# A position transform taken out of its own stage and set between the matmuls of attention, with its sine tables made in the input projection

**Profile.** The page is one execution under the profiler, slowest core; times in us unless marked ns, Lnnn a source line. Parts: engine busy times, 40 slices in busy tenths (PEclk is TensorE's granted clock), DMA queues, the critical chain, the costliest instruction groups (busy, mean ns, idle before and its releaser), DMA issues. The chain is left out here.

```text
span 2534.0 us, 50757 instructions; the slowest of 8 cores (2517.3 to 2534.0 us)
## 1 busy us (share of the span) xinstructions
PE 2331.6 (92%) x20476; PEld 1631.6 (64%) x20752; DVE 1208.4 (48%) x1864; ACT 1619.3 (64%) x2012; POOL 337.0 (13%) x333
## 2 busy tenths in 40 slices
PE   4999799999999999999856489999999999999998
PEld 2444477777777777777634267676858585858585
DVE  3665122223322222223275557575848484848484
ACT  3444399999999999999845544343535252525352
POOL 2000000000100000000000022131313131313131
PEclk9999899999999999999968589999999999999999
DMA  8222322222232111100065623333424151515241
GB/s 165 84 85 76 24 33 33 32 36 34 33 37 33 27 27 26 27 22 10 2 181 146 160 92 109 125 117 110 141 95 156 66 176 51 184 67 171 71 150 50
DMA packets 142887, 206.75 MB, mean 82 GB/s; under 512 B 77200, under 2 KB 102416, under 8 KB 141456
## 3 DMA queue, kind: packets, MB, share of 16 engines
q1 hardware_dynamic: 91600, 179.89, 22.9%
q0 software_dynamic: 51056, 23.60, 7.8%
HBM read 197.68 MB, written 46.66 MB: 96 GB/s over the span
## 5 line engine op out<-in xcount | busy, mean ns | idle before, releaser
L482 ACT ACTIVATE Eb<-p 128x1024 bf16<-128x1024 f32 x1024 | 953.3, 1074 | 6.8 <-PE p L433 2.9
L452 PEld LDWEIGHTS p<-VA,Eb 128*128 128x128 bf16 x8192 | 546.7, 98 | 229.0 <-issue 10.0
L452 PE MATMUL p<-VA,Eb 128*128 128x129 bf16 x8192 | 641.8, 221 | 4.4 <-ACT Eb L482 0.3
L926 PE MATMUL p<-mixT,wup 128*128 128x257 bf16 x5632 | 624.7, 273 | 12.3 <-DMA wup<-wup_s 6.5
L926 PEld LDWEIGHTS p<-mixT,wup 128*128 128x128 bf16 x5632 | 544.8, 97 | 92.6 <-issue 14.3
L962 ACT ACTIVATE tgv<-p,wcv 128x512 f32<-128x512 f32 x352 | 273.3, 776 | 251.7 <-PE p L926 251.7
L901 PE MATMUL p<-Wdn,aT 128*128 128x512 bf16 x1376 | 306.5, 379 | 1.7
L1017 DVE SCALAR_TENSOR_TENSOR tgv<-p,wcv,tgv 128x512 f32<-128x512 f32 x352 | 264.1, 750 | 91.4 <-ACT tgv L962 91.4
L874 POOL TENSOR_TENSOR aT<-tgv 128x512 bf16<-128x512 f32 x176 | 223.7, 1271 | 421.8 <-DVE tgv L1018 421.8
L1018 DVE SCALAR_TENSOR_TENSOR tgv<-p,wcv,tgv 128x512 f32<-128x512 f32 x352 | 264.4, 751 | 12.5
L427 PE MATMUL p<-QB,KT 128*128 128x512 bf16 x819 | 252.3, 382 | 5.8 <-ACT Eb L482 0.2
(11 more groups left out here) (141 smaller groups left out, 1704.5 us busy)
## 6 DMA issues: line engine op xcount, KB each, us to landing
wup<-wup_s SPq DMA_DIRECT2D x176, 512.0 KB, 3.5
xt<-x SPq DMA_DIRECT2D x32, 512.0 KB, 3.9
x<-x SPq DMA_DIRECT2D x32, 512.0 KB, 4.5
y<-x SPq DMA_DIRECT2D x32, 512.0 KB, 2.6
wup_s<-w_up POOLq DMA_DIRECT2D x16, 704.0 KB, 8.0
QB<-q_s SPq DMA_DIRECT2D x128, 64.0 KB, 2.2
y_s<-Yb SPq DMA_DIRECT2D x64, 128.0 KB, 1.7
Y<-y_s SPq DMA_DIRECT2D x16, 512.0 KB, 13.7
```

The lines of the kernel that those rows point to most:

```text
L452: ins = e.matmul(bank(n, g)[:, k * 129:(k + 1) * 129], lhsT=Eb[:, si % NE, c, j * 128:(j + 1) * 128], rhs=VA[:, kt, h, :], start=(kt == 0 ...
L482: ins = e.activation(out=Eb[:, si % NE, :, :].rearrange("p c n -> p (c n)"), in_=ps[:, 0:1024], func=AF.Exp, scale=0.125)
L926: ins = e.matmul(pp[:, 255 + half * 257:512 + half * 257], lhsT=wup[n % NW][:, gv, kc, :], rhs=mixT[:, kc, col:col + 257], start=(kc == 0) ...
```

**Timings so far.**

| what | us |
|---|---|
| three runs, median (lowest to highest) | 2539.49 (2532.38 to 2563.87) |
| the profiled execution, its own time | 2535.49 |
| its span, first to last instruction, slowest core | 2534.0 |
| spans of the eight cores | 2517.3 to 2534.0 |

**Task.**

```python
h = rmsnorm(x, g_mix[l]);  z = h @ w_in[l]            # 1024 -> 2048: q, k, v, u
s = einsum('bqhcd,bkhcd->bhcqk', q, k) * scale - slopes * dist
p = softmax(s);  a = p[:, :, 0] - lam * p[:, :, 1];  o_da = a @ v     # all keys, no mask
o_da = rmsnorm(o_da, g_subln[l]) * (1.0 - lambda_init)
f = jnp.fft.fft2(u, axes=(1, 3), norm="ortho").real   # over 4096 positions and 128 channels
o_ft = einsum('bsgc,gcd->bsgd', f, w_ft)
x = x + concatenate([o_da, o_ft]) @ w_out[l]
h = rmsnorm(x, g_ffn[l]);  gate, val = dwconv(h @ w_up[l])
x = x + (silu(gate) * val) @ w_down[l];  y = rmsnorm(x, g_final)
```

**Change tried.** The Fourier stage is gone as a block of its own. What it did stands in the two stages ahead:

- In the projection, VectorE makes the phases (`transform_preparations` at tile 0, `phases` at tiles 3 to 14: 64 of 128x128 and 8 of 128x1024), ScalarE the sines at tile 0 and, two at a time, at tiles 6, 9, 12 and 15, in the half of `VA` that is not yet written; SP stores the table to DRAM (`mb_s`). TensorE does the merge with w_ft at tile 0. ScalarE's sum of squares writes its elementwise result into `xn` and no longer into a tile of its own.
- In attention, SP loads the table back into `mix[:, 2:4]` at the head of the stage. In blocks 0 to 21 the fourth bank is used for up to seven things in turn: `step_z` at steps 5, 13 and 22, `step_y` at 9, 16 and 26, `turn` at 19. In blocks 22 to 29 there are `step_t` at 5, 10, 15 and 23. Each use waits until VectorE has taken the one before out of the bank; all are taken out by VectorE, in the order of `evict`.
- The keys of head 0 lie in the place of w_out, those of head 1 in the place of four tiles of x (and later of the transform's reloaded rows). w_out is loaded in block 28, four tiles of x in block 30. w_down is loaded at the head of the last stage, `gfin` behind it, with a semaphore of its own that `final_norm(0)` waits for.

The diff, cut to its core:

```diff
+                            if t == 0:
+                                for half in range(2):
+                                    e.wait_ge(s_prep, 5 + half)
+                                    e.activation(out=WC[:, half * 128:(half + 1) * 128], in_=ci2[:, half, :], func=AF.Sin, ...)
...
+                            if 6 <= t < 18 and t % 3 == 0:
+                                c = t // 3 - 2
+                                for i in range(2):
+                                    e.wait_ge(s_ph, 2 * c + i + 1)
+                                    if c >= 1 and i == 0:
+                                        e.wait_ge(s_mbst, 16 * c)
+                                    e.activation(out=MBst[:, i * 1024:(i + 1) * 1024], in_=PH[i].rearrange("p b n -> p (b n)"), func=AF.Sin, scale=SC4096, bias=nbias[:, 0:1]).then_inc(s_MB, 1)
...
+                    def phases(t):
+                        for o in range(6 * (t - 3), 6 * (t - 2)):
+                            c, i = divmod(o, 9)
...
+                            if i < 8:
+                                e.scalar_tensor_tensor(out=PH[c % 2][:, i, :], in0=kp, scalar=row[:, 8 * c + i:8 * c + i + 1], in1=offt, op0=ALU.mult, op1=ALU.add).then_inc(s_phs, 1)
+                            else:
+                                e.wait_ge(s_phs, 11 + 8 * (c + 1))
+                                e.tensor_single_scalar(out=PH[c % 2], in_=PH[c % 2], scalar=4095, op=ALU.bitwise_and).then_inc(s_ph, 1)
...
+                def uses_of(n):
+                    if n < 22:
+                        u = [(s0, "z", 3 * n + i) for i, s0 in enumerate((5, 13, 22)) if 3 * n + i < 64]
+                        u += [(s0, "y", 3 * n + i) for i, s0 in enumerate((9, 16, 26)) if 3 * n + i < 64]
+                    elif n < 30:
+                        u = [(s0, "t", 4 * (n - 22) + i) for i, s0 in enumerate((5, 10, 15, 23))]
...
+                    if n >= 1:
+                        u.append((19, "turn", n - 1))
...
+                    for a in range(2):
+                        e.dma_start(out=mix[:, 2 + a, :], in_=mb_s[:, a * 4096:(a + 1) * 4096]).then_inc(s_mbl, 16)
...
+                    def step_y(n, b):
+                        if b == 0:
+                            e.wait_ge(s_mbl, 32)
+                        e.matmul(bank(n, 3), lhsT=MB[:, b // 32, b % 32, :], rhs=Zb[b % 2][:], start=True, stop=True).then_inc(s_y, 1)
...
+                        for i, (s0, kind, u) in enumerate(uses[n]):
+                            if s0 == kt:
+                                if i >= 1:
+                                    e.wait_ge(*use_evicted(*uses[n][i - 1][1:]))
+                                elif n >= 1:
+                                    e.wait_ge(s_oev, 3 * n)
...
                         if n >= 1:
                             combine(n - 1)
+                            if rest[0][1] != "turn":
+                                evict(n, *rest[0][1:])
+                                rest = rest[1:]
                             if n + 1 < NBK:
                                 e.wait_ge(s_qk, NT * n)
                                 bias_q(e, n + 1)
                             normalize(n - 1)
+                        for _, kind, u in rest:
+                            evict(n, kind, u)
...
-                e.wait_ge(s_gf, 32)
+                e.wait_ge(s_gf, 16)
```

More of the change, by code:

```diff
@@ L54, in build_program @@
     q_s = nc.dram_tensor("q_s", [NH, 8, 128, 512], BF16).ap()
+    mb_s = nc.dram_tensor("mb_s", [128, 64 * 128], BF16).ap()
     with ExitStack() as st:
@@ L167, in a_sync @@
                             store_q((t - 10) // 4, 3)
+                        if 10 <= t < 22 and t % 3 == 1:
+                            c = (t - 10) // 3
+                            e.wait_ge(s_MB, 2 * c + 2)
+                            e.dma_start(out=mb_s[:, c * 2048:(c + 1) * 2048], in_=MBst).then_inc(s_mbst, 16)
                     for sp in (NSP - 2, NSP - 1):
@@ L215, in a_tensor @@
                                     ins.then_inc(s_proj, 1)
+                            if t == 0:
+                                e.wait_ge(s_sin, 2)
+                                e.wait_ge(s_wfs, 16)
+                                for g in range(4):
+                                    for ri in range(2):
+                                        c0 = (512 if g < 2 else 1536) + g % 2 * 256 + ri * 128
+                                        ins = e.matmul(p8[:, c0:c0 + 128], lhsT=WC[:, ri * 128:(ri + 1) * 128], rhs=wfs[:, g, :], start=True, stop=True)
+                                ins.then_inc(s_gp, 1)
                             if sp < NSP:
@@ L332, in a_vector @@
                                 scaled(t + 1)
+                            if t == 0:
+                                transform_preparations()
+                                e.wait_ge(s_gp, 1)
+                                for i in range(2):
+                                    e.tensor_scalar(out=G[:, 2 * i:2 * i + 2, :].rearrange("p g n -> p (g n)"), in0=p8[:, 512 + 1024 * i:1024 + 1024 * i], scalar1=FT_NORM, scalar2=None, op0=ALU.mult).then_inc(s_G, 1)
                             if sp < NSP:
                                 position_tables(t)
+                            if 3 <= t < 15:
+                                phases(t)
                             if sp > 0:
@@ L388, in bank, with use_evicted @@
                     return pq[:, b0:b0 + 512]
+                def uses_of(n):
[4 more added lines that the diff above has]
+                        u = [(s0, "t", 4 * (n - 22) + i) for i, s0 in enumerate((5, 10, 15, 23))]
+                    else:
+                        u = []
+                    if n >= 1:
+                        u.append((19, "turn", n - 1))
+                    return sorted(u)
+                uses = [uses_of(n) for n in range(len(blocks))]
+                def use_evicted(kind, i):
+                    return {"z": s_zev, "y": s_yev, "t": s_fev, "turn": s_mix}[kind], i + 1
                 def b_sync(e):
@@ L455, in av, with step_z, step_t @@
                         ins.then_inc(s_av, 1)
+                    def step_z(n, b):
+                        ps = bank(n, 3)
+                        for g in range(4):
+                            for ri in range(2):
+                                ins = e.matmul(ps[ri * 64:(ri + 1) * 64, g * 128:(g + 1) * 128], lhsT=mix[:, 4 + g, b:S_LEN:64], rhs=G[:, g, ri * 128:(ri + 1) * 128], start=(g == 0), stop=(g == 3))
+                        ins.then_inc(s_z, 1)
+                    def step_y(n, b):
+                        if b == 0:
+                            e.wait_ge(s_mbl, 32)
+                        e.matmul(bank(n, 3), lhsT=MB[:, b // 32, b % 32, :], rhs=Zb[b % 2][:], start=True, stop=True).then_inc(s_y, 1)
+                    def step_t(n, m):
+                        q, g = divmod(m, 4)
+                        if g == 0:
+                            e.wait_ge(s_y2[q % 2], 32 * (q // 2 + 1))
+                        for k in range(YC):
+                            ins = e.matmul(bank(n, 3)[:, k * 64:(k + 1) * 64], lhsT=Y2[:, q % 2, k, g * 128:(g + 1) * 128], rhs=T2[:], start=(k == 0), stop=(k == YC - 1))
+                        ins.then_inc(s_f, 1)
                     def turn(m):
@@ L470, in b_tensor @@
                         av(si)
-                        if kt == 20 and n >= 1:
-                            turn(n - 1)
+                        for i, (s0, kind, u) in enumerate(uses[n]):
[4 more added lines that the diff above has]
+                                    e.wait_ge(s_oev, 3 * n)
+                                if kind == "z":
+                                    step_z(n, u)
+                                elif kind == "y":
+                                    step_y(n, u)
+                                elif kind == "t":
+                                    step_t(n, u)
+                                else:
+                                    turn(u)
                     turn(NBK - 1)
@@ L744, in build_program @@
-        with ExitStack() as ph:
-            NX1 = 7
             NW = 4
@@ L757, in build_program @@
             ssF = sb("ssF", [128, 8], F32, ph)
-            s_gf = sem("f_gf")
-            s_x = [sem("f_xin%d" % i) for i in range(NX1)]
+            s_gf, s_gfin = sem("f_gf"), sem("f_gfin")
+            s_x = s_x1in
             s_y = [sem("f_y%d" % i) for i in range(NX1)]
@@ L831, in f_sync @@
                 load_wup(2)
-                e.dma_start(out=gfin[:], in_=gfin_d.partition_broadcast(128)).then_inc(s_gf, 16)
+                e.wait_ge(s_wdnc, 16 * 11)
+                for i in range(0, NCH, 11):
+                    e.dma_start(out=Wdn[:, i:i + 11, :], in_=wdn_s[i * 128:(i + 11) * 128, :].rearrange("(i p) n -> p i n", p=128)).then_inc(s_wd, 16)
+                e.dma_start(out=gfin[:], in_=gfin_d.partition_broadcast(128)).then_inc(s_gfin, 16)
                 for b in range(NB):
```

378 lines of the change are left out of this document (169 added, 209 removed).

**Effect.** Faster: a run takes 3.2% less time than it did.

| | before | changed |
|---|---|---|
| median of the runs, us | 2537.65 | 2460.55 |
| the profiled execution, us | 2535.49 | 2458.6 |
| spans of the eight cores, us | 2517.3 to 2534.0 | 2439.8 to 2457.1 |

The ratio of changed to before is 0.968, with a 95% interval of 0.963 to 0.974; it leaves out one of the four runs of the changed kernel, 2811.5 us, in which the cores of one die had a granted clock of 0.83 in place of 0.98. The forecast was 2440 us: the sign and most of the steps hold, the gain came out 20 us smaller.

What follows compares the result with a forecast made beforehand. Attention was taken as bound by ScalarE, TensorE right behind; the Fourier stage as a serial piece. -156 + 44 + 20 + 5 - 11 = -98 from 2535.5 gave 2437.5, with half the offset to the median 2440 us; range 2405 to 2480.

Steps and rivals of the forecast that it cites:

- The Fourier stage, -156: Stage between projection and attention: it goes entirely, -156 us, nothing left outside the two stages ahead.
- the head of the last stage, -11: Ahead of the MLP: the residual add no longer waits for the second gain vector, -11 us (bounds -5, -13).
- The wait for the table, +20: Attention block 0: step_y waits 17.5 us for the table, plus 3 for half-clock steps; bounds 0 and 30.
- The matmuls in attention, +44: TensorE in attention: z, y and t add 59.5 us, less 15 of free time; bounds 10 and 87.
- VectorE in attention, at nothing: Bank evictions in attention: VectorE takes them out in time, so waits for them cost nothing.
- The tables in the projection, +5: Projection: VectorE's phases 1 us, ScalarE's sines 3, w_ft's weights 1; bounds 0 and 18.
- a sign that I had named for being wrong: Projection: tiles of more than 8 us would show the prediction wrong.
- The drain: ScalarE in the projection: by the skill's 1.38 us per table switch, the sum would be 5.5 us more.
- VectorE becomes the bound of the projection: Rival, projection: VectorE's added work costs +18 in place of +5, total 2453 us; chance 0.12.
- The table was late: Answers the rival of a table in time for block 0: no 20 us stall, total 2420 us; chance 0.12.
- attention swallowed nothing: Answers the rival that attention's spare time swallows the matmuls: +0 in place of +44, 2396 us; chance 0.08.
- the slower case: Rival, attention: strided weight loads do not overlap, 153 us in place of 44, total 2549 us; chance 0.04.

Runs made afterwards that it cites:

- before_gfin: Kernel before, VectorE waiting only for the first gain vector at the last stage's head; first output to first up projection 45.6 us, against 56.1.
- table_first: Changed kernel with the sine table's two loads issued ahead of the convolution's weights; 2442.3 us, 0.966 of before; block 0 33.65 us.
- no_phases: Changed kernel without VectorE's 64 phases and 8 maskings, two memsets instead; tile 5 to tile 16 took 92.0 us, against 97.3.
- no_switch: Changed kernel with the projection's eight large sines made plain copies, so ScalarE keeps its table; tile 5 to tile 16 took 88.0 us, against 97.3.
- repair_b: Changed kernel with table loaded first, sines moved into ScalarE's wait, position tables later, lambda within block 0, query stores ahead of x loads; 2412.5 us, 0.954 of before.
- repair_c: As repair_b, with w_ft loaded behind the fourth tile of x and merged at tile 3; 2411.1 us, 0.951 of before.
- z_spread: Changed kernel with each step_z's eight matmuls set one at a time behind score matmuls; 2598.7 us, 1.025 of before.
- z_contig: Changed kernel with z's weights read from 64 adjacent positions, without the stride; attention blocks 1 to 21 took 31.39 us each, against 32.24.

**Why the prediction was right or wrong.**

- **The Fourier stage, -156, and the head of the last stage, -11.** Right: the two are one stretch, 224.4 to 56.7 us, -167.7. before_gfin shows the second part alone.
- **The wait for the table, +20.** Right in mechanism: table_first gave back 17.5. Block 0 grew by 19.9, of which 2.3 are its own z and y, so the term is 17.6: a wait of 15.4 in the mean against 17.5 worked out, and 2.2 for steps at half the clock where I had 3. That the slowest core's 17.29 lies so near is luck in part. There the convolution's second load landed 24.5 us behind the first exponential (338.6 - 314.1) where I had 20.6 (316.9 - 296.3), and the table was there 6.3 us later (344.9) in place of 9.7; the two misses cancel.
- **The matmuls in attention, +44.** The mechanism was right, and so was y (0.22, forecast 0.22); t was 0.24 for 0.30. The 0.5 us free per block was not measured by itself; the sum closes with it. The term mis-sized is z: 0.76 us in place of 0.56, 64 x 0.20 = 13 us (0.74 and 12 us by the median). I put "about 0.12 on top" of a pace of 0.44 because only the first strided load seemed to stand alone. It is made up otherwise: 0.28 once per z, and 0.48 for the matmuls. If the stride's 0.29 all belongs to the matmuls, the rest is 0.19 for eight of 128 columns, half the turn's pace of 0.055 each; that would fit two of them running at once on 64 columns each, which no run tested. The stage came to +55.3.
- **VectorE in attention, at nothing.** Right: TensorE shows no wait for an eviction of z, y or t worth a row; the one long wait behind the first exponential is for the table.
- **The tables in the projection, +5.** This step failed: +17.5, at the edge of its bound, and a sign that I had named for being wrong came: from tile 5 to 16 a tile takes 97.3 / 11 = 8.8 us, over the 8 named. "A table load of 1.28 us and 2.0 us of sines" left out the way back: each group of sines costs two loads, and the second stands ahead of the logarithm that VectorE, and the next tile, wait for. And the 1 us "charged" for VectorE's 22 us of phases rested on its six long waits for staging tiles as spare time. They are not spare: they end when a store lands, the store stands behind a load of x, and that load goes out only when VectorE has normed a tile. Work put ahead of the norm moves the end of the wait along with it. no_phases puts VectorE's part at 5.3 us, no_switch ScalarE's at 9.3, repair_b shows that all but 2.3 of the 14.0 us can be had back (85.6 against 83.3), and repair_c gives the load and merge of w_ft 3 to 4 us where I had 1.
- **The drain.** The Trainium skill, "ScalarE: Activation LUTs", section "What ACT_TABLE_LOAD costs", adds some 1.38 us of drain to each switch. Here the load began 0.20 us behind the root's last instruction, and the sine 0.02 behind the load: the trace does not show that drain, and the measurement decides. Double loads, not drains, are ScalarE's part of what the stretch lost.
- **The rivals.** "VectorE becomes the bound of the projection" had the price (+18) and a third of the cause. The table was late, attention swallowed nothing, and strided loads do overlap within a z, so the slower case did not come; z_spread is what it looks like where they don't.

Sum: -167.7 + 55.3 + 17.6 + 17.5 - 1.8 = -79.1 against -98. The projection and z make up the difference.

**What to carry to other kernels.**

Before a wait of an engine is counted as room, follow what ends it: if that is started by the engine's own next result, work put ahead only moves it. A function from another table on ScalarE costs two loads, and the second falls on whoever uses the old table next; let it fall into a wait on purpose. Matmuls with narrow, strided weights, like those of a z, belong together in one piece rather than one by one between wide ones, and a large load that is wanted soon does not belong behind a load of single elements.

**What the runs showed of the hardware.**

- Between loads of 128 columns, one strided load of 64 columns with its matmul costs 0.36 us (z_spread); eight in a row cost 0.76, and without the stride 0.47 (z_contig).
- A weight load of 64 columns is no shorter than one of 128 (109 and 98 ns), and a stride of 64 elements doubles it (214 ns). The Trainium skill, "TensorE: Matmul & The Clock Gate", section "Weight-path perf modes — Fast Weight Load (FWL) and DoubleRow", keeps the fast weight load for 128 columns; these rows fit that, but do not show which loads were fast ones.
- A load of 1 MB that stood behind 4-byte elements waited for them; once these were through, up to 415 GB/s moved while it and the load behind it ran, about twice the 217 GB/s of the earlier trace rows.
